# Order of TensorE's work in the second attention: small products together, gate products in one run

### What is the reference?

```python
def stick_breaking_attention(q, k, v):
    ...
    def one_block(args):
        z = jnp.einsum('bhqd,bhkd->bhqk', q_blk, k).astype(jnp.float32) * scale
        causal = key_pos[None, :] < q_pos[:, None]
        log_1m = jnp.where(causal, jax.nn.log_sigmoid(-z), 0.0)
        suffix = lax.cumsum(log_1m, axis=3, reverse=True) - log_1m
        att = jnp.where(causal, jnp.exp(jax.nn.log_sigmoid(z) + suffix), 0.0)
        return jnp.einsum('bhqk,bhkd->bhqd', att.astype(v.dtype), v)
    ...

def second_block(x, p, ...):
    h = rmsnorm(x, norm_mix_g[l])
    proj = h @ w_in[l]
    u_x, u_g, q, k, v, g_lru, g_att = jnp.split(proj, split_idx, axis=-1)
    ...
    y_att = stick_breaking_attention(to_heads(q), to_heads(k), to_heads(v))
    ...
    merged = jax.nn.sigmoid(g_lru) * (y_lru @ w_br_lru[l]) + jax.nn.sigmoid(g_att) * (y_att @ w_br_att[l])
    x = x + merged @ w_out[l]
    ...

def reference(x, ...):
    x = first_block(x, ...)
    return second_block(x, ...)
```

### Which lines change?

In each turn the scores of turn n+2 move from the head of the turn to behind the weighing, the turning comes first, and all 12 gate products follow behind the scores. In the last turn, which has no gate unit, the two halves of the branch products (`lru_rows`) stand behind the weighing in the same way. The waits and the number of instructions stay.

```diff
--- before.py
+++ after.py
@@ -2512,12 +2512,6 @@
             for n in range(HEADS2):
                 j, qt = divmod(n, TT)
                 nk = qt + 1
-                if n + 2 < HEADS2:
-                    z_scores(n + 2)
-                if n + 1 < HEADS2:
-                    gate_rows(n + 1, 0, 0)
-                else:
-                    lru_rows(0, 0)
                 pe.wait_ge(ev("att_ready"), n + 1)
                 if n:
                     pe.wait_ge(ev("attT_ready"), n)
@@ -2526,15 +2520,17 @@
                         last = tr(ps[:, 5, (h * nk + k) * P:(h * nk + k + 1) * P],
                                   att(n % 2)[:, h, k * P:(k + 1) * P], ident[:])
                 last.then_inc(ev("att_turned"), 1)
-                if n + 1 < HEADS2:
-                    gate_rows(n + 1, 0, 1)
-                else:
-                    lru_rows(1, 0)
                 if n:
                     weigh_values(n - 1)
+                if n + 2 < HEADS2:
+                    z_scores(n + 2)
                 if n + 1 < HEADS2:
-                    gate_rows(n + 1, 1, 0)
-                    gate_rows(n + 1, 1, 1)
+                    for t in range(TT):
+                        for e in range(2):
+                            gate_rows(n + 1, t, e)
+                else:
+                    lru_rows(0, 0)
+                    lru_rows(1, 0)
             weigh_values(HEADS2 - 1)
             pe.wait_ge(ev("p_loaded"), 16 * TT)
             for c in range(2):
```

### What does the profiler show before the change?

One profiled execution on the slowest core, in us unless ns is written; L12 is line 12 of the kernel. 1 busy time (PEld: TensorE's weight loads), 2 busy tenths in 40 slices (PEclk: granted clock), 3 DMA queues, 4 the chain that ended last, 5 costly groups with the idle time before them and its releaser, 6 DMA issues.

```text
span 871.6 us, 12561 instructions
## 1 busy us (share of the span) xinstructions
PE 790.8 (91%) x5043; PEld 608.9 (70%) x5043; DVE 506.1 (58%) x823; ACT 376.3 (43%) x626; POOL 47.8 (5%) x114
## 2 busy tenths in 40 slices
PE   6998999999668666979999999999999999999995
PEld 5987788664334423459988776678878888888874
DVE  6787668211011030087948886677676777666665
ACT  6574767211001100064556556565345544444454
POOL 5000120101001101000000000000000000000000
PEclk9999999999899788999999999999999999999998
DMA  9970185899999999996328544346554555555101
GB/s 275 375 258 18 50 339 223 335 417 417 421 421 421 420 420 422 403 332 212 131 91 299 191 156 137 106 155 231 177 187 145 193 198 189 194 193 193 49 1 49
DMA packets 77995, 205.76 MB, mean 236 GB/s; under 512 B 5720, under 2 KB 48896, under 8 KB 65648
## 3 DMA queue, kind: packets, MB, share of 16 engines
q1 hardware_dynamic: 69454, 150.44, 48.4%
q0 software_dynamic: 8480, 54.49, 15.4%
q10 hardware_dynamic: 2, 0.00, 0.0%
HBM read 203.87 MB, written 1.05 MB: 235 GB/s over the span
## 4 chain that ended last, share of the span: by engine, by line
PE 66%; DMA 14%; DVE 10%; ACT 6%; issue 3%; POOL 0%; ACTq 0%; SPq 0%; DVEq 0%
DMA big<-in_w_gate 13%; PE ps L2088 10%; PE ps L2090 10%; PE ps L2089 10%; PE ps L2239 6%; PE ps L2609 5%; PE ps L2427 3%; PE ps L2610 3%; PE ps L1910 2%; PE ps L1911 2%; PE ps L1912 2%; ACT WH L698 2%; DVE WL L1195 2%; PE ps L2215 2%; PE ps L2428 2%
## 5 line engine op out<-in xcount | busy, mean ns | idle before, releaser
L1195 DVE TENSOR_TENSOR WL<-big,WH 128x1024 fp32r<-128x1024 f32 x154 | 186.3, 1222 | 57.0 <-ACT WH L698 56.2
L698 ACT ACTIVATE WH<-big 128x1024 fp32r<-128x1024 f32 x154 | 160.0, 1052 | 80.2 <-PE ps L2090 55.1
L2239 PE MATMUL ps<-big 128*32 128x256 f32 x1024 | 73.7, 451 | 39.7 <-DMA big<-in_w_gate 29.6
L2088 PE MATMUL ps<-WH,XX 128*128 128x512 f32 x240 | 99.0, 413 | 1.8 <-DVE big L1704 1.4
L2090 PE MATMUL ps<-WL,XX 128*128 128x512 f32 x240 | 93.8, 391 | 0.0
L2089 PE MATMUL ps<-WH,XX 128*128 128x512 f32 x240 | 93.7, 391 | 0.0
L2239 PEld LDWEIGHTS ps<-big 128*32 128x32 f32 x1024 | 40.6, 129 | 73.7 <-issue 61.4
L2609 PE MATMUL ps<-XX,WH 128*128 128x512 f32 x256 | 90.4, 395 | 0.2 <-DVE WL L1195 0.2
L1572 DVE TENSOR_TENSOR big<-big,ps 128x256 f32<-128x256 f32 x8 | 3.4, 421 | 119.6 <-ACT big L948 119.6
L2610 PE MATMUL ps<-XX,WL 128*128 128x256 f32 x256 | 71.7, 280 | 0.0
L2427 PE MATMUL ps<-XX,WH 128*128 128x512 f32 x192 | 68.1, 399 | 0.5 <-DVE XX L1687 0.5
(11 more groups left out here) (410 smaller groups left out, 1438.9 us busy)
## 6 DMA issues: line engine op xcount, KB each, us to landing
big<-in_w_in SPq DMA_DIRECT2D x35, 1024.0 KB, 9.2
big<-in_w_gate SPq DMA_DIRECT2D x16, 1024.0 KB, 16.3
big<-in_w_up SPq DMA_DIRECT2D x16, 1024.0 KB, 18.4
big<-in_w_down SPq DMA_DIRECT2D x16, 1024.0 KB, 18.6
big<-in_w_gate POOLq DMA_DIRECT2D x16, 1024.0 KB, 18.3
big<-in_w_up POOLq DMA_DIRECT2D x16, 1024.0 KB, 19.9
big<-in_w_down POOLq DMA_DIRECT2D x16, 1024.0 KB, 20.6
big<-in_w_mlp_up SPq DMA_DIRECT2D x16, 1024.0 KB, 5.6
```

The source lines that it names most:

```text
L698: s.activation(dst, src, ACT.Copy).then_inc(ev("unit_high"), 1)
L1195: v.tensor_tensor(dst, src, h.bitcast(F32), ALU.subtract).then_inc(ev("unit_split"), 1)
L2088: mm(o, h, WH[:, b, w], start=first, stop=False, skip_group_check=skip)
L2239: last = mm(ps[j * CAP:(j + 1) * CAP, 1, up * FF:(up + 1) * FF], x(c)[:, j * CAP:(j + 1) * CAP], slabs[j][:, c * FF:(c + 1) * FF], start=c ...
```

### What were the times without the change?

| what | value |
|---|---|
| time, median of 3 runs | 874.89 us (873.76 to 876.84) |
| the profiled execution | 873.29 us, span 871.6 us |
| busy in the span | PE 790.8 us (91%), DVE 506.1 (58%), ACT 376.3 (43%) |
| L1195, DVE, low part of a unit | x154, mean 1222 ns |
| L698, ACT, high part of a unit | x154, mean 1052 ns |
| chain that ended last | PE 66%, DMA 14%, DVE 10%, ACT 6% |

### What was expected?

TensorE was taken to set the pace, busy all 9.02 us of a pair. Ring 4.3 plus ScalarE 2.4, less a few tenths of borders, gave about +6 us: 880.9 us, between 876.0 and 885.0.

### Faster or slower?

Change in run time: +1.1%.

The changed kernel takes 885.17 us (median of 6 runs, 882.84 to 887.67), against 876.24 us (873.76 to 876.84) for the kernel before in the same comparison: ratio 1.0107, 95% interval 1.009 to 1.0123. It is slower by 8.9 us. The forecast was 880.9 us, that is 6.0 us on the 874.89 us known then, with a range up to 885.0. The direction held and the size did not: 2.9 us of the miss of 4.3 us are the change's effect, and the other 1.35 us are the kernel before, whose median over six runs came out higher.

A forecast was written before the change was run, and what follows sets the result against it.

The forecast's parts named there:

- the ring: TensorE's turning, weighing and scores and VectorE's mask-to-product work wait on each other; pair 9.6 against 9.02 us, seven pairs 4.3 us.
- The handoff from VectorE to TensorE: Passing work between the two engines, assumed to take 0.1 to 0.2 us per handoff in each turn.
- ScalarE's term: In every fourth turn the weighing waits for ScalarE, which opens two gates late: about 0.8 us, three times, 2.4 us.
- a few tenths of borders: In the last turns, fewer switches between TensorE's product blocks take a few tenths of a us off the sum.
- The borders: On TensorE three blocks of small products per turn become one; a pair could shrink from 9.02 to about 8.7 us.
- the ring stays hidden behind the 12 gate products: Strongest opposite case: only the borders' 0.3 us per pair show, ending at 872.4 us; chance of faster 0.07.

### Why the prediction had the right cause and too small a size

**The main cause was named rightly.** The forecast was 6.0 us more: 4.3 for a ring of waits between TensorE and VectorE, 2.4 for late work on ScalarE, less a little at the end. The kernel got 8.9 us slower, and the ring is the main cause: each of seven pairs of turns took 0.71 us longer, 5.0 us in all. The change puts the scores of turn n+2 behind the turning of turn n. That turning waits for VectorE's product of turn n, and VectorE, in order, does the mask on those scores, a unit's low part (1.22 us), two scans and the next product before the next turning may start. The ring takes 5.17 us up to a turning of 256 keys, where TensorE's own work is done after about 4.2. With the scores alone put back ahead of the turning the kernel fell from 885.2 to 878.9 us; with the scores alone moved in the kernel before it rose from 876.1 to 892.2; and in the changed kernel with TensorE untouched and VectorE's low part moved ahead of its mask it fell to 879.4. The Trainium skill, page "PSUM — Partial Sum Buffer", section "Engine vs sequencer instructions", says that VectorE's queue is strictly first in, first out. The trace agrees. The low part that started at 554.18 stood behind a mask that waited 1.55 us, though its input, the unit's high part, was written by 548.64 + 1.05 = 549.69:

```profile
548.64 1.05 ACT L698 ACTIVATE WH<-big 128x1024 fp32r<-128x1024 f32 x1
```

**The ring's size was nearly right.** Forecast: 5.1 and 4.5 us for a long and a short turn, a pair 9.6 against 9.02. Measured: 5.17 and 4.56, a pair 9.73. (A pair is two turns, one long and one short.) Over seven pairs the forecast had 4.3 us, though its own rounded figures, 9.6 less 9.02, give 4.1; at the measured 0.71 a pair it is 5.0. The handoff from VectorE to TensorE is 0.06 us, less than the 0.1 to 0.2 assumed; the small products run 1.50 and 1.70 us up to the mask, more than the 1.4.

**ScalarE's term was oversized in the middle.** In every fourth turn the weighing waits for ScalarE to copy the last pair's values, and the longer run of gate products makes ScalarE late. The forecast put that at 0.8 us in each of three turns, 2.4 us. Measured: 0.33 us in each, 1.0 us, since it runs beside the ring: a turning that already starts late hides most of it. With VectorE's low part moved and the turnings thus free of their wait, the same weighing waited 1.23 us.

**The step that failed is the end of the stretch, and in part its start.** The sum counted the last turns as a gain: it took "a few tenths of borders" off there (from 6.7 to about 6, a border being the change on TensorE between gate products and small ones). In truth the last turns cost most of what was missing. From the first scores to the end of the attention's turns, the traces show 9.1 us more: seven pairs at 0.71 and three times 0.33 make 6.0 of the 9.1 us, and of the other 3.1 the part from turn 12 on holds 2.5 (it went from 16.86 to 20.04 us, of which one pair's 0.71 is counted above). The rest, some 0.6 us, lies in turns 0 and 1, where the first turning waited 0.41 us for VectorE, with a block of scores and three gate products fewer ahead of it. Two things stand in turns 13 to 15 that the middle has not. VectorE has two more low parts (0.76 us) in its queue before the scans, so the turning of turn 14 waited again, 0.64 us. And in turn 15 the weighing waited 1.19 us for the copy of the values: the last gate opens in turns 14 and 15, but the sum counted that wait three times, not four. These two waits make 1.8 of the 2.5 us; the remainder is not split further. With both kinds of wait taken away (the low part ahead of the mask, and ScalarE's copy ahead of its gates), the part from turn 12 on went from 20.04 to 16.77 us. Against the 16.86 before the change the borders thus gave 0.1 us there, not a few tenths.

The terms balance. Against the forecast the ring cost 0.7 us more and ScalarE's middle term 1.4 us less, and the two ends, taken as a gain of 0.7, cost 3.1: together 3.1 us above the forecast 6.0, which is the 9.1 of the traces. Two things beside the steps moved the end result. The overpriced ScalarE term hid part of the gap. And the kernel before had a median of 876.24 us in the comparison, not the 874.89 from which the forecast started: the measured time passed the upper end of the range by 0.2 us, and the 8.9 us alone would have lain inside the 10.1 that the range left on this side.

**The borders were real.** The forecast let a pair shrink from 9.02 to about 8.7 us if nothing waited. With both waits taken away a pair takes 8.57 us, and the kernel 874.7 against 876.9 us before the change (ratio 0.998, 0.9963 to 0.9997). The Trainium skill, page "TensorE: Matmul & The Clock Gate", section "Step-by-step: what each phase is for", says that weights can be loaded ahead while earlier products run, but the products keep their order. No run here shows what part of a border's cost is the weights. The other outcome that the forecast weighed, that the ring stays hidden behind the 12 gate products and 872.4 us results, did not come: TensorE's own 4.2 us don't cover 5.17.

### What carries over to other kernels?

When an instruction moves behind a wait, follow what it feeds: if its consumer's engine must come round to the very event of that wait, a ring is closed, and its length, all in-order work of both engines included, is to be set against the busy engine's work per turn. The cheapest cure may lie on the other engine: 1.2 us of work that needs nothing from the ring, put ahead of the instruction that waits, won 5.8 us here. And price the first and last turns by themselves; the steady turn has neither their extra work nor their missing cover.

### What did the runs show of the hardware that was not expected?

A block of small products costs TensorE slightly more or less by what stands ahead of it. From the start of a 256-key turning to the start of the weighing behind it, TensorE took 0.58 us in the changed kernel, where the turning had waited (557.51 to 558.09), and 0.53 us with both waits taken away, where it came straight behind gate products (564.80 to 565.33). For the 128-key turning it was 0.37 us (552.34 to 552.71) and 0.31. The wait is not needed for the difference: with the scores back ahead of the turning no turning waited, and the same stretch took 0.59 (556.34 to 556.93) and 0.36 us (560.67 to 561.03) right behind the small products of the scores. Why a block is shorter behind gate products stays open.

The idle 0.8 us in every other turn did not lower the granted clock, which is 1.00 in the window of the changed kernel as in that of the kernel before. The handoff from VectorE's product to TensorE's turning took 0.06 us (557.45 to 557.51).
